# Extra products between the first x tiles, statistics of x two tiles ahead, and c and q of the last block kept in SBUF

**Profiler page.** The page is one execution under the profiler, slowest core; times in us unless marked ns, Lnnn a source line. Parts: engine busy times, 40 slices in busy tenths (PEclk is TensorE's granted clock), DMA queues, the critical chain, the costliest instruction groups (busy, mean ns, idle before and its releaser), DMA issues.

```text
span 791.8 us, 16304 instructions; the slowest of 8 cores (783.2 to 791.8 us)
## 1 busy us (share of the span) xinstructions
PE 687.2 (87%) x5260; PEld 431.3 (54%) x5260; DVE 425.2 (54%) x875; ACT 375.4 (47%) x652; POOL 272.7 (34%) x337
## 2 busy tenths in 40 slices
PE   4888899988898798888895789999999999999786
PEld 3544555654455455454574456666665556666352
DVE  4423535242456766757565455455655656455663
ACT  4355645664647667465553243444434443344231
POOL 2523322211206334255252134233333444333362
PEclk8599999999999999999999799999999999999899
DMA  8614879596955934949887962767777556667612
GB/s 240 220 54 101 170 161 164 93 129 122 208 156 140 232 110 125 240 100 155 237 145 127 217 117 53 158 114 166 141 132 164 119 117 128 153 135 127 140 54 80
DMA packets 87186, 113.78 MB, mean 144 GB/s; under 512 B 45552, under 2 KB 59376, under 8 KB 85568
## 3 DMA queue, kind: packets, MB, share of 16 engines
q1 hardware_dynamic: 81136, 101.97, 56.1%
q0 software_dynamic: 5968, 10.76, 11.3%
HBM read 78.73 MB, written 34.88 MB: 143 GB/s over the span
## 4 chain that ended last, share of the span: by engine, by line
PE 46%; DVE 15%; issue 15%; DMA 10%; POOL 8%; ACT 3%; SPq 1%; DVEq 1%; POOLq 0%; ACTq 0%
PE ps_mm L1480 11%; PE ps_mm L1691 8%; PE ps_mm L1648 7%; PE ps_mm L1496 5%; DMA SR_s<-sb_sr 4%; POOL sb_tt L948 4%; DMA sb_ut<-sb_xn 3%; DVE sb_bs L1365 2%; DVE sb_cs L1345 2%; PE ps_bb L1587 2%; DMA sb_st<-SR_s 2%; DVE sb_tt L1385 2%; PE ps_pd L1600 2%; DVE sb_xn L1202 2%; DMA sb_xt<-xl 1%
## 5 line engine op out<-in xcount | busy, mean ns | idle before, releaser
L1480 PE MATMUL ps_mm<-sb_ut,sb_w_mx 128*128 128x512 bf16 (+1 forms) x512 | 123.9, 391 | 4.8 <-DMA sb_ut<-sb_xn 2.5
L1345 DVE SCALAR_TENSOR_TENSOR sb_cs<-sb_cs,sb_gd,ps_pd 128x514 f32<-128x514 f32 x112 | 83.6, 747 | 31.9 <-PE ps_pd L1600 28.0
L1110 ACT ACTIVATE sb_cb<-sb_cs,sb_gd 128x514 bf16<-128x514 f32 x120 | 85.3, 717 | 20.2 <-DVE sb_cs L1345 19.1
L1496 PE MATMUL ps_mm<-sb_mxt,sb_cd 128*128 128x512 bf16 x320 | 79.4, 382 | 8.7 <-DVE sb_sr L1316 6.3
L1480 PEld LDWEIGHTS ps_mm<-sb_ut,sb_w_mx 128*128 128x128 bf16 x512 | 49.8, 100 | 61.6 <-issue 12.8
L948 POOL TENSOR_TENSOR sb_tt<-sb_tt,sb_c 128x1024 f32<-128x1024 f32 x15 | 31.9, 2130 | 129.1 <-DVE sb_tt L1385 129.1
L1055 ACT ACTIVATE sb_mxt<-ps_mm 128x512 bf16<-128x512 f32 (+1 forms) x64 | 37.8, 595 | 75.5 <-PE ps_mm L1480 75.2
L1125 ACT ACTIVATE sb_px<-ps_mm 128x512 bf16<-128x512 f32 x34 | 20.3, 597 | 112.0 <-PE ps_mm L1636 112.0
L1202 DVE SCALAR_TENSOR_TENSOR sb_xn<-sb_xt,sb_ssr,sb_g_in 128x1024 bf16<-128x1024 f32 x32 | 43.4, 1356 | 50.5 <-POOL sb_ssr L844 48.1
L1636 PE MATMUL ps_mm<-sb_w_px,sb_utp 128*128 128x512 bf16 x240 | 61.2, 401 | 6.1 <-DVE sb_oo L1405 3.1
L1691 PE MATMUL ps_mm<-sb_w_out,sb_ym 128*128 128x512 bf16 x256 | 60.4, 379 | 3.6 <-POOL sb_ym L956 3.1
(11 more groups left out here) (176 smaller groups left out, 1325.9 us busy)
## 6 DMA issues: line engine op xcount, KB each, us to landing
sb_xt<-xl SPq DMA_DIRECT2D x32, 512.0 KB, 6.0
sb_oo<-xl SPq DMA_DIRECT2D x16, 512.0 KB, 10.0
out<-sb_oo SPq DMA_DIRECT2D x15, 512.0 KB, 3.8
HF_s<-sb_hf SPq DMA_DIRECT2D x14, 512.0 KB, 8.6
sb_hf<-HF_s SPq DMA_DIRECT2D x14, 512.0 KB, 8.9
VAR_s<-sb_var SPq DMA_DIRECT2D x16, 257.0 KB, 4.0
sb_wst<-w_mx SPq DMA_DIRECT2D x4, 1024.0 KB, 17.7
UT_s<-sb_ut SPq DMA_DIRECT2D x8, 512.0 KB, 5.3
```

Of the source, the lines that this page charges most:

```text
L1110: e.activation(out=k.CB[T % 2][h][:, :, :], in_=k.CS[h][:, :, :], func=AF.Copy, scale=k.GD[:, T - 16, 4 * d + h:4 * d + h + 1]).then_inc(s ...
L1345: op = e.scalar_tensor_tensor(out=k.CS[h][:, :, :], in0=k.CS[h][:, :, :], scalar=scale, in1=k.PD[:, :, 0:257], op0=ALU.mult, op1=ALU.add)
L1480: op = e.matmul(ps[:, 0:n], lhsT=k.WMX[:, cc // 2, kc, (cc % 2) * 128:(cc % 2 + 1) * 128], rhs=k.UT[b % 2][:, kc, 2:2 + n], start=(kc == 0 ...
L1496: op = e.matmul(ps[:], lhsT=k.CD[:, cc * 5 + j, :], rhs=k.MXT[b % 2][:, cc, j:j + 512], start=(j == 0), stop=(j == 4))
```

**Old kernel.**

| what | value |
|---|---|
| time of the profiled execution | 792.83 us |
| span of its slowest core (core 7) | 791.8 us |
| spans of the eight cores | 783.2 to 791.8 us |
| TensorE busy (PE) | 687.2 us, 87% of the span |
| VectorE, ScalarE, GpSimd busy | 425.2, 375.4, 272.7 us |
| granted clock of core 7, mean | 0.961 |
| granted clock of slices 1, 2 and 3 of 40 (19.8 us each) | 0.8, 0.5, 0.9 |
| chain that ended last, by engine | PE 46%, DVE 15%, issue 15%, DMA 10%, POOL 8%, ACT 3% |

**Reference program.**

```python
u = rms_norm(h, norm_in_g[l])                      # per row of x
proj = jnp.einsum('bsd,de->bse', u, w_in[l])
pool_x, pool_z, m_x, m_z = jnp.split(proj, ...)
y_pool = pool_mixer(pool_x, pool_w[l], pool_scale[l]) * jax.nn.silu(pool_z)
# mlstm_branch(m_x):
c = jax.nn.silu(centred_depthwise_conv(u, conv_w, conv_b))
q, k, v = headwise(c, w_q), headwise(c, w_k), headwise(u, w_v)
gates = einsum(concat(q, k, v), w_gates) + b_gates
h = mlstm_chunkwise(forward) + flip(mlstm_chunkwise(backward))   # chunks of 128
y_m = (normalised h * mh_norm_w + skip_w * c) * jax.nn.silu(m_z)
h = h + jnp.einsum('bse,ed->bsd', concat(y_pool, y_m), w_out[l])
return rms_norm(h, norm_out_g)
```

**Patch.** It has four parts. The x tiles 0 to 2 are loaded ahead of the first piece of `w_mx`. After the turns of x tiles 1 to 4, TensorE does a new step `warm`: four products of 512 columns into a PSUM bank, whose result nothing reads; three of the eight `fold` steps and their eviction move into the list of block 0. The statistics of x tiles 7 and up are taken two tiles ahead in place of one, and those of tiles 5 and 6 together. In the backward pass c and q of tiles 28 to 31 are read where block 7 left them in SBUF (`CTB[1]`, `QTB[1]`) and no longer loaded for 28 to 30, and the loads of x rows for tiles 31 to 29 are issued later.

```diff
@@ -37,8 +37,8 @@
     out = []
     for x in tiles:
         turn = [("xT", x), ("uTd" if x % 2 else "uTa", x)] if x < N_TPE else [("xtr", x)]
-        out.append((1.0, ([("xstat", 5)] if x == 5 else []) + [("xn", x)] + ([("xstat", x + 2)] if x < 3 else []) + ([("xdma", x + 3)] if 5 <= x + 3 < 32 else [])))
-        ahead = [("xstat", x + 1)] if 5 <= x < 31 else []
+        out.append((1.0, ([("xstat", 5), ("xstat", 6)] if x == 5 else []) + [("xn", x)] + ([("xstat", x + 2)] if x < 3 else []) + ([("xdma", x + 3)] if 5 <= x + 3 < 32 else [])))
+        ahead = [("xstat", x + 2)] if 5 <= x < 30 else []
         out.append((1.0, turn + ahead + ([("utst", x // 4)] if x % 4 == 3 and x >= 15 else [])))
     return out
 
@@ -287,7 +287,7 @@
 def fold_lists(b):
 
     if b == 0:
-        return [(1.0, [])] + [(0.3, [("bdt", i)]) for i in range(24, 32)]
+        return [(0.3, [("fold", cc)]) for cc in range(5, 8)] + [(0.3, [("foldev",)])] + [(0.3, [("bdt", i)]) for i in range(24, 32)]
     if b == 1:
         return [(1.5, [("aq", h), ("aqev", h)]) for h in range(2)] + [(0.5, [("ldpw",)])]
     if b == 2:
@@ -299,16 +299,14 @@
 
 def order():
     folds = [[("bdt", 8 * n + cc) for n in range(3)] for cc in range(8)]
-    steps = [("xdma", 0), ("wmx", 0)] + [("xdma", x) for x in range(1, 5)] + [("wmx", j) for j in range(1, 4)]
+    steps = [("xdma", x) for x in range(3)] + [("wmx", 0), ("xdma", 3), ("xdma", 4)] + [("wmx", j) for j in range(1, 4)]
     steps += [("gdiag",), ("cd", 0), ("cd", 1), ("xstat", 0), ("grow", 0), ("grow", 1)]
-    steps += [s for f in folds[:5] for s in f] + [("xstat", 1), ("wca", 0), ("fold", 0), ("fold", 1)]
+    steps += [s for f in folds[:5] for s in f] + [("xstat", 1), ("fold", 0)]
     for x in range(5):
         steps += [s for _, e in x_list([x]) for s in e]
-        if x == 0:
-            steps += [s for f in folds[5:] for s in f]
-        if x < 3:
-            steps += [("fold", 2 * x + 2), ("fold", 2 * x + 3)]
-    steps += [("foldev",), ("wcd", 1), ("wcp", 2), ("wcp", 3)]
+        steps += {0: [("wca", 0), ("fold", 1), ("fold", 2)], 1: [s for f in folds[5:] for s in f] + [("fold", 3)], 2: [("fold", 4)]}.get(x, [])
+        steps += [("warm", x)] if x >= 1 else []
+    steps += [("wcd", 1), ("wcp", 2), ("wcp", 3)]
     for b in range(5):
         tiles = x_list([x for x in range(4 * b + 5, 4 * b + 9) if x < 32])
         tiles = [(6.0, [])] + tiles + [(0.5, [])] if b == 0 else tiles + [(1.5, [])]
@@ -319,9 +317,8 @@
     steps += scan_blocks()
     share = sum(w for w, _ in bulk) / 14
     steps = paced(steps, (("px", 8), ("pz", 8), ("mz", 8), ("out", len(WO_ROWS))))
-    steps += [("ldx", 30), ("ldx", 29)]
     for T in range(31, 16, -1):
-        steps += ([("ldx", 31)] if T == 29 else []) + [("ldc", T - 1), ("ldqv", T - 1)]
+        steps += {29: [("ldx", 31), ("ldx", 30)], 28: [("ldx", 29)]}.get(T, []) + ([("ldc", T - 1)] if T <= 28 else []) + [("ldqv", T - 1)]
         if T == 17:
             return steps + last_tiles(bulk)
         if 16 <= T <= 28:
@@ -681,23 +678,19 @@
         elif kind == "ldc":
             T = a[0]
             b, i = T // 4, T % 4
-            if T >= 28:
-                sp.after("pe", "S", 0, 31)
-                sp.after("pe", "gate", 7)
-                sp.wait_ge("cst1", 32)
-            if T <= 28:
-                sp.after("pool", "ym", T + 3)
+            sp.after("pool", "ym", T + 3)
             sp.wait_ge(f"cst{b % 2}", 16 * ((b - 4) // 2 + 1))
-            e.dma_start(out=k.C3[T % 3][:, :, :], in_=k.C_s[b - 4, :, i * 1024:(i + 1) * 1024].rearrange("p (c q) -> p c q", q=128)).then_inc(s[f"ldc{T % 3}"], 16)
+            e.dma_start(out=k.C3[(T - 1) % 3][:, :, :], in_=k.C_s[b - 4, :, i * 1024:(i + 1) * 1024].rearrange("p (c q) -> p c q", q=128)).then_inc(s[f"ldc{(T - 1) % 3}"], 16)
         elif kind == "ldqv":
             T = a[0]
             b, i = T // 4, T % 4
             sp.after("pe", "B", 0, 31, 1)
             sp.wait_ge("qst1", 32)
-            if T <= 29:
+            if T <= 28:
                 sp.after("pe", "B", 1, T + 2, 1)
-            sp.wait_ge(f"qst{b % 2}", 16 * ((b - 4) // 2 + 1))
-            e.dma_start(out=k.Q3[T % 2][:, :, :], in_=k.Q_s[b - 4, :, i * 1024:(i + 1) * 1024].rearrange("p (c q) -> p c q", q=128)).then_inc(s[f"ldqv{T % 2}"], 16)
+            if T <= 27:
+                sp.wait_ge(f"qst{b % 2}", 16 * ((b - 4) // 2 + 1))
+                e.dma_start(out=k.Q3[T % 2][:, :, :], in_=k.Q_s[b - 4, :, i * 1024:(i + 1) * 1024].rearrange("p (c q) -> p c q", q=128)).then_inc(s[f"ldq{T % 2}"], 16)
             sp.after("pe", "U", 0, 30, 3)
             if T <= 29:
                 sp.after("pe", "U", 1, T + 2, 3)
@@ -711,9 +704,8 @@
             sp.after("dve", "xn", 31)
             if T <= 29:
                 sp.after("pe", "U", 1, T + 2, 3)
-            sp.wait_ge(f"ldc{T % 3}", 16 * (ldx_nth(T) - (1 if T % 3 == 1 else 0)))
             e.dma_start_transpose(out=k.CT3[T % 2][:].rearrange("p (c q) -> p c q", q=128),
-                                  in_=k.C3[T % 3][:, :, :].rearrange("p c q -> p (c q)")).then_inc(s[f"ldct{T % 2}"], 16)
+                                  in_=c_of(sp, k, T)[:, :, :].rearrange("p c q -> p (c q)")).then_inc(s[f"ldct{T % 2}"], 16)
         elif kind == "ldh":
             T = a[0]
             if T == 29:
@@ -763,11 +755,11 @@
 
 def c_of(lane, k, T):
 
-    if T == 31:
+    if T >= 28:
         lane.after("act", "conv", 7, 7)
-        return k.CTB[1][:, 3, :, :]
-    lane.wait_ge(f"ldc{T % 3}", 16 * (ldx_nth(T) - (1 if T % 3 == 1 else 0)))
-    return k.C3[T % 3]
+        return k.CTB[1][:, T - 28, :, :]
+    lane.wait_ge(f"ldc{(T - 1) % 3}", 16 * ((27 - T) // 3 + 1))
+    return k.C3[(T - 1) % 3]
 
 
 def qv_of(lane, k, T):
@@ -777,7 +769,11 @@
         lane.wait_ge("pool_vr", 16)
         lane.after("dve", "SR", 0, 31)
         return k.QTB[1][:, 3, :, :], k.VAR[1], k.SR
-    lane.wait_ge(f"ldqv{T % 2}", 48 * ((31 - T) // 2 + (1 - T % 2)))
+    lane.wait_ge(f"ldqv{T % 2}", 32 * ((31 - T) // 2 + (1 - T % 2)))
+    if T >= 28:
+        lane.after("dve", "q", 7, 7)
+        return k.QTB[1][:, T - 28, :, :], k.VA3[T % 2], k.ST[T % 2]
+    lane.wait_ge(f"ldq{T % 2}", 16 * ((27 - T) // 2 + 1))
     return k.Q3[T % 2], k.VA3[T % 2], k.ST[T % 2]
 
 
@@ -934,9 +930,12 @@
         elif kind == "sct":
             T = a[0]
             c = c_of(pool, k, T)
-            if T == 31:
+            if T >= 28:
                 pool.wait_ge("cst1", 32)
-            elif T <= 29:
+                pool.after("pe", "S", 0, 31)
+                pool.after("pe", "cT", 31)
+                pool.after("pe", "gate", 7)
+            if T <= 29:
                 pool.wait_ge(f"ldct{T % 2}", 16 * ((31 - T) // 2))
             e.tensor_tensor(out=c[:, :, :], in0=c[:, :, :], in1=k.SKIP.unsqueeze(2).broadcast_to([128, 8, 128]),
                             op=ALU.mult).then_inc(s["pool_sct"], 1)
@@ -951,7 +950,7 @@
             if T <= 29:
                 pool.after("pe", "wo", T + 2, 1)
             else:
-                pool.after("pe", "B", 0, 31, 1)
+                pool.after("pe", "B", 1, T, 1)
                 pool.wait_ge("qst1", 32)
             e.tensor_tensor(out=k.YM[T % 2][:, :, :], in0=k.TT[:, :, :], in1=k.SMZ[p % 2][:, :, t:t + 128], op=ALU.mult).then_inc(s["pool_ym"], 1)
         elif kind == "osh":
@@ -1461,6 +1460,10 @@
             pe.wait_ge("pool_one", 1)
             pe.after("dve", "gdiag")
             e.matmul(mm(pe, k, *st)[:], lhsT=k.ONE[:], rhs=k.GDG[:, 4 * half:4 * half + 4, :], start=True, stop=True).then_inc(s["pe_grow"], 1)
+        elif kind == "warm":
+            pe.wait_ge("pool_cd", 1)
+            for _ in range(4):
+                e.matmul(k.BB[:, 1, :], lhsT=k.IDB[:], rhs=k.CD[:, 0:4, :], start=True, stop=True)
         elif kind == "mxh":
             cc = a[0]
             wait_u(pe, 0)
```

**After the run.** Faster: a run takes 1.3% less time than it did.

| | before | after |
|---|---|---|
| median of the runs | 794.8 us | 783.5 us |
| ratio to before, 95% interval | | 0.9867 (0.9832 to 0.9903) |
| time of the profiled execution | 792.83 us | 781.71 us |
| span of its slowest core (core 7 in both) | 791.8 us | 780.6 us |
| spans of the eight cores | 783.2 to 791.8 us | 771.4 to 780.6 us |

The kernel became 1.33% faster, about 10.5 us of 792. Disturbed runs are left out of the ratio, not of the medians above.

A forecast was written before the change was run, and what follows sets the result against it. TensorE, 87% busy and working its list in order, was taken to bound the kernel. Opening -2 to -3 us, tile 7's wait -3 us and the turn of the scan -4.5 us sum to about -10 us: 782.5 us, between 776 and 789.

The forecast's parts named there:

- The turn of tile 7 no longer waits: In the turns of the x tiles: statistics two tiles ahead remove the 3.13 us wait for normalised rows, -3 us.
- The turn of the scan: First backward product of tile 30: its 3.71 us wait for scores and the slow product behind both go, -4.5 us.
- The first product with w_mx 2 us earlier: In the opening: x tiles 1 and 2 landing ahead of w_mx and three folds gone start it about 2 us earlier.
- The added products raise the clock: In the opening: if they do so before the first w_mx product, it and the next shorten by up to 1.7 and 1 us.
- A net of 2 to 3 us from the opening: Whole opening: earlier and shorter first products, less 2 us given back by three folds in block 0, net -2 to -3 us.

**Why the prediction came out right, and where its parts did not.**

The forecast was 10 us less than before, and the kernel became 1.33% faster, 10.5 us (ratio 0.9867, 0.9832 to 0.9903). The main cause is that statistics of x taken two tiles ahead removed waits of TensorE in block 0: with them alone put back to one tile ahead the ratio was 0.9931, so they carry about 5 us of the 10.5. The second cause is the transfers at the turn of the scan, which carry about 3.5 us (0.9911 with both of them put back). The intervals of these ratios are 0.003 to 0.004 to either side, so each size is uncertain by about 4 us, and the 2 us that are left over need no further cause. That the two parts count is clearer on one chip: with the statistics put back the kernel took 785.0 to 786.7 us, and 776.1 to 782.9 us in three kernels that keep them; with the turn put back it took 781.4 to 785.3 us, and 779.1 to 780.1 us in one that keeps it (and has the opening of before, which did not matter). The waits themselves come and go on every core.

- *The turn of tile 7 no longer waits, 3 us.* Right in mechanism: the wait was 3.1 us on all eight cores, is gone, and is back with the statistics one tile ahead. The term was too small. The wait of tile 5 also shrank from 3.5 to 2.6 us, as much as its normalising became shorter (2.20 to 1.28 us, on every core), and a later wait for the suffix sums on GpSimd, 1.8 us, went too. From the turn of tile 5 to the first forward score the part is worth 7.3 us on the median core; not all of it was seen at the end.
- *The turn of the scan, 4.5 us.* Right. The first backward product of tile 30 waited 3.3 to 5.1 us for its scores on the eight cores, and no longer does; the product behind it went from 3.00 to 1.91 us on the slowest core. The stretch from the first backward product to the first output product shrank by 4.9 us on the median core, while the ratios give 3.5 us. What the forecast did not see is that either half would have done: with only the residual rows loaded early the scores landed 9.9 us after their issue and no core waited; with only c and q loaded again they landed after 11.9 us and three cores waited, at most 2.1 us; with both, 15.2 us and all eight waited.
- *The first product with w_mx 2 us earlier.* Wrong, and this is the step that failed: on the median core it started at 31.2 us in place of 31.4. The sum took folds out of the way but did not put the added products in their place. On the slowest core four of them took 1.71 us between the turns of tiles 2 and 3, at the lower level of the clock, and four more 1.71 us in front of the first product. Nor were they all that stood there: without them that product came only 0.6 us earlier, behind a chain of normalising and turning the tiles.
- *The added products raise the clock, up to 2.7 us.* Right in part. From the start of the first to that of the last of the eight matmuls of the first product it was 1.51 us on six cores, where it had been 2.94 us on six and, with one matmul missing from the trace, 2.56 us on two; without the added products it was 2.8 us or more, or 2.56 us with one missing, on every core. Against that gain stand the three folds that moved into block 0, about 0.7 us each: with the whole opening of before put back the first gate product came at the same 65.3 us, and the ratio was 0.9851.
- *A net of 2 to 3 us from the opening.* Wrong: nothing that the time shows. That the total came out right is in part luck: the 2 to 3 us that the opening failed to bring were made up by the statistics, which brought about 2 us more than their term.

**What to carry to other kernels.**

Look for the waits of the bounding engine that end a chain of small steps on other engines, and begin that chain one turn earlier: here two small edits to the order of steps were worth about 5 us. For a transfer that arrives late, add up what stands ahead of it on its queue and compare the landing with the time at which it is wanted; as soon as it lands in time, taking more away brings nothing, and undoing one of two such cuts shows nothing. Products added for the clock stand on the path of the work that they should speed up, so charge their own time, at the lower clock, before counting the gain.

**What the runs showed of the hardware.**

The normalising of tile 5 on VectorE took 2.20 us before and 1.29 us after (1.28 or 1.29 on every core), and TensorE's wait for it fell by the same 0.91 us, from 3.52 to 2.61. Before, a GpSimd product lay over it, and the next GpSimd step, 0.22 us elsewhere, took 1.08 us. Timeline before, and then the one after:

```profile
48.34 1.25 POOL L854 TENSOR_TENSOR sb_cd<-sb_idb,sb_sm 128x640 bf16<-128x640 bf16 x1
48.48 2.20 DVE L1202 SCALAR_TENSOR_TENSOR sb_xn<-sb_xt,sb_ssr,sb_g_in 128x1024 bf16<-128x1024 f32 x1 [14.95 <-POOL sb_ssr L844]
...
49.68 1.08 POOL L842 TENSOR_SCALAR sb_ssr<-sb_ssr 128x1 f32<-128x1 f32 x1
```

```profile
47.98 1.29 DVE L1201 SCALAR_TENSOR_TENSOR sb_xn<-sb_xt,sb_ssr,sb_g_in 128x1024 bf16<-128x1024 f32 x1 [7.97 <-POOL sb_ssr L840]
48.18 1.17 POOL L838 TENSOR_SCALAR sb_ssr<-sb_ssr 128x1 f32<-128x1 f32 x1 [0.30 <-ACT sb_junk L1018]
```

In both, the step that starts second is the one that is stretched, and it ends after the first. The Trainium skill, page "SBUF — State Buffer", section "Who interferes with whom", says that the two engines contend only for one shared pair of ports, held exclusively, that a VectorE instruction with two inputs in SBUF contends with a GpSimd instruction that reads SBUF, and that the order of issue decides who blocks. By that rule 2.20 us is the 1.11 us until the GpSimd product ends at 49.59 and then 1.09 us of its own, 0.2 less than its time alone; the trace agrees to that.

The granted clock can read high where it is not. In the stretches of the opening after the change (us, then busy time of each engine, then the granted clock, the DMA share and GB/s):

```profile
15.00:20.00 5.00, 5.00 (x25) 3.78 (x25) 2.60 (x12) 3.87 (x5) 1.29 (x3) 1.00 0.98 315
20.00:25.00 5.00, 3.95 (x20) 2.64 (x20) 2.33 (x2) 1.37 (x3) 2.04 (x2) 1.00 1.05 351
```

The row says 1.00, yet folds take 1.29 us there, as they did before at a granted 0.50, and four products of 512 columns take 1.71 us, as long as eight of them take in a `w_mx` product a few microseconds later (1.73 us in the chain, at a granted 1.00). In this core's trace the first record of the clock comes only at 25.9 us; on five of the other cores records begin at 9.4 to 11.1 us, and they show 0.50 from 14.5 us at the latest until 26.5 us or later. The durations decide. The Trainium skill, page "TensorE: Matmul & The Clock Gate", section "Seeing it yourself", warns that the clock's events in a trace have been seen to be unreliable; this trace agrees.
